# Splitting GpSimd's low-part subtractions into four pieces of 128x512

**Profiler page.** One profiled execution on the slowest core, in us unless ns is written; L12 is line 12 of the kernel. 1 busy time (PEld: TensorE's weight loads), 2 busy tenths in 40 slices (PEclk: granted clock), 3 DMA queues, 4 the chain that ended last, 5 costly groups with the idle time before them and its releaser, 6 DMA issues.

```text
span 1415.3 us, 16924 instructions
## 1 busy us (share of the span) xinstructions
PE 1281.5 (91%) x7166; PEld 679.7 (48%) x7166; DVE 418.6 (30%) x906; ACT 275.4 (19%) x497; POOL 130.1 (9%) x36
## 2 busy tenths in 40 slices
PE   4988898999899999899988999998979999999985
PEld 3977897878553433334333343433424433434321
DVE  4589588625441210111101010210101210102104
ACT  3345235551011111111111111111001111111101
POOL 2035474300400000000000000000000000000000
PEclk9999999889999999999999999999989999999998
DMA  8556223065679999999999999999976999999992
GB/s 276 127 127 147 92 90 120 7 183 166 251 287 386 392 417 418 416 416 417 418 418 418 413 366 417 419 417 415 411 293 268 418 418 414 400 412 418 418 418 89
DMA packets 113029, 453.42 MB, mean 320 GB/s; under 512 B 14456, under 2 KB 42360, under 8 KB 79512
## 3 DMA queue, kind: packets, MB, share of 16 engines
q1 hardware_dynamic: 112920, 451.94, 81.9%
HBM read 449.31 MB, written 2.62 MB: 319 GB/s over the span
## 4 chain that ended last, share of the span: by engine, by line
PE 58%; DMA 29%; DVE 6%; issue 3%; POOL 2%; ACT 2%; SPq 0%; DVEq 0%; ACTq 0%; POOLq 0%
DMA w1s<-w_dram 26%; PE bank L1345 17%; PE bank L1357 9%; PE bank L1420 4%; PE bank L1319 4%; PE bank L1748 3%; DMA raw_w<-w_in_dram 3%; PE bank L1554 2%; PE bank L1555 2%; PE bank L1556 2%; PE bank L1424 2%; PE bank L1756 2%; POOL w_lo L341 2%; PE bank L1291 2%; PE bank L1649 1%
## 5 line engine op out<-in xcount | busy, mean ns | idle before, releaser
L1345 PE MATMUL bank<-w1s,arena 128*64 128x512 f32 x1312 | 292.8, 595 | 22.3 <-DMA w1s<-w_dram 22.2
L963 DVE TENSOR_SCALAR arena<-bank 128x256 f32<-128x256 f32 x64 | 24.2, 420 | 803.9 <-PE bank L1345 660.9
L1345 PEld LDWEIGHTS bank<-w1s,arena 128*64 128x64 f32 x1312 | 92.2, 137 | 207.5 <-issue 157.4
L1554 PE MATMUL bank<-hT_hi,w_hi 128*128 128x256 f32 x416 | 124.7, 300 | 9.1 <-POOL w_lo L341 4.6
L573 ACT ACTIVATE arena<-arena 128x256 f32<-128x256 f32 x64 | 23.9, 416 | 520.7 <-DVE arena L963 520.7
L1345 PE MATMUL bank<-w1s,consts 128*64 128x512 f32 x480 | 107.2, 595 | 15.8 <-DMA w1s<-w_dram 15.8
L1555 PE MATMUL bank<-hT_lo,w_hi 128*128 128x256 f32 x416 | 121.3, 292 | 0.0
L1556 PE MATMUL bank<-hT_hi,w_lo 128*128 128x256 f32 x416 | 121.0, 291 | 0.0
L341 POOL TENSOR_TENSOR w_lo<-raw_w,w_hi 128x2048 fp32r<-128x2048 f32 x21 | 103.1, 4914 | 165.2 <-ACT w_hi L520 165.2
L1357 PE MATMUL bank<-gh,arena 128*64 128x512 f32 x512 | 114.1, 596 | 0.5 <-ACT arena L580 0.5
L1357 PE MATMUL bank<-w2s,arena 128*64 128x512 f32 x512 | 113.6, 595 | 0.0
(11 more groups left out here) (261 smaller groups left out, 1210.8 us busy)
## 6 DMA issues: line engine op xcount, KB each, us to landing
w1s<-w_dram SPq DMA_DIRECT2D x128, 2048.0 KB, 21.8
w2s<-w_dram SPq DMA_DIRECT2D x32, 2048.0 KB, 19.0
gh<-w_dram SPq DMA_DIRECT2D x32, 2048.0 KB, 17.9
raw_w<-w_in_dram SPq DMA_DIRECT2D x24, 1024.0 KB, 5.0
w1s<-wo_dram SPq DMA_DIRECT2D x2, 2048.0 KB, 15.1
lngb<-lnp_dram SPq DMA_DIRECT2D x3, 1024.0 KB, 6.7
raw_w<-w_in_dram SPq DMA_DIRECT2D x8, 256.0 KB, 4.3
w1s<-wb_dram SPq DMA_DIRECT2D x1, 2048.0 KB, 8.7
```

Source lines behind the costliest of these rows:

```text
L1345: ins = mm(o, lhsT=tokens(2 * j + k), rhs=w1s[:, s, 2048 * k + c:2048 * k + c + cols], start=False, stop=j == W1C - 1 and k == 1, skip_gro ...
L1554: mm(o, lhsT=hi[:, k, j], rhs=hT_hi[:, k, :], start=k == 0, stop=False)
```

**Timings so far.**

| what | before |
|---|---|
| median of the runs | 1416.8 us |
| profiled execution, its own time | 1417.23 us |
| span of the profile | 1415.3 us |
| PE busy | 1281.5 us (91%) |
| DVE busy | 418.6 us (30%) |
| ACT busy | 275.4 us (19%) |
| POOL busy | 130.1 us (9%), 36 instructions |
| POOL subtractions at L341 | 21, together 103.1 us, mean 4914 ns |
| DVE taps at L1093 | 120, together 79.1 us, mean 730 ns |
| mean granted clock of PE | 0.97 |

**Task.**

```python
h = layer_norm(x, ln_in_g, ln_in_b)                        # (256, 1024) float32
proj = h @ w_in                                            # one projection, 6920 columns
aq, ak, av, az, ab, aa, b_glu, cq, ck, cv, gate_logits = jnp.split(proj, ...)
# A: gated delta rule; B: depthwise convolution of width 31, layer norm, swish; C: window attention
mixed = gates[..., 0, :] * y_a + gates[..., 1, :] * y_b + gates[..., 2, :] * y_c
h = layer_norm(ALPHA * h + mixed @ w_out, ...)
h = layer_norm(ALPHA * h + moe_ffn(h, ...), ...)           # top 4 of 32 experts
```

**Modification.** Where GpSimd makes the low part, it now issues four subtractions of 128x512 one after the other, over two of the eight blocks of 256 columns each, in place of one of 128x2048. Only the first waits for the high part, and only the last signals that the low part is ready. The five subtractions on VectorE stay whole.

```diff
+        pool_engine = nc.gpsimd
+
         def low(eng, n):
             eng.wait_ge(sm["hi_ready"], n + 1)
-            eng.tensor_tensor(w_lo[:, n % SPLIT, :, :], raw_w[:, n % RAW, :].rearrange("p (k c) -> p k c", k=DC),
-                              w_hi[:, n % SPLIT, :, :], ALU.subtract).then_inc(lo_ready[n % SPLIT], 1)
+            pieces = 4 if eng is pool_engine else 1
+            for m in range(pieces):
+                k = slice(DC * m // pieces, DC * (m + 1) // pieces)
+                ins = eng.tensor_tensor(w_lo[:, n % SPLIT, k, :], raw_w[:, n % RAW, :].rearrange("p (k c) -> p k c", k=DC)[:, k, :],
+                                        w_hi[:, n % SPLIT, k, :], ALU.subtract)
+            ins.then_inc(lo_ready[n % SPLIT], 1)
```

**Forecast.** The mixer's chain was taken to run through PE and, for 25.7 us, five GpSimd subtractions. Terms 2.4 + 2.0 - 3.3 - 1.0 = +0.1 us, with perhaps 1 us from taps, gave 1416.0 us, range 1411.5 to 1420.5 us.

**Outcome.** The edit saved 0.56% of the run time.

Over 20 executions in the same sessions the kernel before took a median of 1419.03 us and the changed one 1412.24 us (1402.67 to 1419.1). The ratio is 0.9944, with a 95% interval of 0.9930 to 0.9958: about 0.56% faster, or 7.9 us. It is close to the ratio of the two means (1412.02 and 1419.78 us, 0.9945); the two medians alone give 0.9952, or 6.8 us.

The account below looks back on a forecast made before the run.

Parts of the forecast that it names:

- a sum of +0.1 us: Over the mixer's chain: 2.4 us fixed cost plus 2.0 us GpSimd waiting, less 3.3 us at L1158 and 1.0 us at L1115.
- perhaps 1 us of gain: In the mixer, taps that VectorE slips in between pieces bring its later steps forward, worth perhaps 1 us.
- two-input operations of VectorE wait for GpSimd's instruction and get in where it ends: In the mixer, VectorE waits out GpSimd's subtraction; with pieces of about 1.25 us the wait ends at the next piece.
- The list of stalls on the path: VectorE's waits in the mixer counted as shortened by splitting: L1158, about 3.3 us, and L1115, about 2.5 us.
- of which perhaps 1 reaches PE: At L1115, VectorE gets back about 2.5 us of waiting, and perhaps 1 us of it reaches PE.
- 3.3 us back at L1158, on the chain: At L1158, on four elements, 4.51 us beside 0.17 us, the shorter wait gives back about 3.3 us.
- About 4.4 us of longer subtractions on the chain: GpSimd's chained subtractions: 2.4 us fixed cost on five, plus 2 us waiting for VectorE on perhaps three.
- The rival, VectorE taking the path for taps at every boundary, 18 us: Queued taps cost about 1.2 us at three boundaries on five chained subtractions, giving 1431 us; slower by over 1%: chance 0.05.

**Why the prediction was wrong.**

The forecast was next to no change, 1416.0 us with a range of 1411.5 to 1420.5 us, as a sum of +0.1 us and perhaps 1 us of gain. The median was 1412.24 us against 1419.03 us before, ratio 0.9944 (0.9930 to 0.9958), 7.9 us faster. That the time fell inside the range is luck: the forecast started from 1416.8 us and left room for 5.3 us of gain, and over more executions the kernel before took 2.2 us longer than that. In what follows, half n is the n-th, counted from 0, of the 26 projections of 256 columns; the low part of its weights is one subtraction.

**The main cause.** VectorE's operations with two inputs in SBUF wait out a GpSimd instruction that started ahead of them, and at two places the path ran through such a wait: the end of the first layer norm (L893, 5.68 us in place of 1.42 us, against half 0) and a product ahead of the solve (L1115, 3.94 us in place of 0.69 us, against half 13). At a third, the pair of products behind it (L1131, L1137 in the changed kernel, against half 14), the wait was not there before but appears, at 6 us, when the one at half 13 alone is gone: the pair then took 7.48 us in place of 1.53 us. With the subtractions cut VectorE waits for one piece at most. With only the subtractions for halves 0, 1, 13 and 14 split the kernel took 0.9949 (0.9922 to 0.9975) of the time before, as much as with all 21 split. With halves 13 and 14 alone it took 0.9963 (0.9939 to 0.9987). With nothing split and GpSimd held until the layer norm was over it took 0.9969 (0.9950 to 0.9989).

Point by point:

- *That two-input operations of VectorE wait for GpSimd's instruction and get in where it ends* was right. The longest operation of L893 took 5014 ns before and the same line 1762 ns after. The Trainium skill, "SBUF — State Buffer", section "SBUF: two separate sides", says that VectorE and GpSimd take a shared pair of ports as an exclusive lock for a whole instruction; the trace agrees, and an operation with one input in PSUM (L1144) took 0.69 us three times beside a subtraction that ran from 206.70 to 211.30 us. But it is not two-input operations alone that wait: the scaling of four numbers, whose one tensor input lies in SBUF (L1159), took 1.22 us for 0.17 us beside the pieces.
- *The list of stalls on the path* was the step that failed. The prediction counted what splitting gives back at L1115 and L1158, read from the middle of the mixer. It did not have the layer norm's L893, whose 5.69 us for two operations stood on the chain at 16.37 us beside 1.42 us for the two before them. After the split VectorE's first subtraction starts 2.7 us earlier. With that stall alone avoided, by a wait and no split, the kernel gained 4.4 us (1.6 to 7.1 us).
- *"of which perhaps 1 reaches PE"* for L1115 was sized too small. PE's wait of 2.9 us behind it is gone, and from half 13 to half 14 GpSimd's schedule moved 2.5 us forward (starts at 137.13 and 152.57 us before, 135.23 and 148.21 us after), though half 13 itself became 2.7 us longer.
- *3.3 us back at L1158, on the chain*, was wrong. That operation did fall from 4.51 to 0.17 us, but the scaling of the same four numbers behind it took 1.22 us for 0.17 and the four taps behind that 4.59 us for 1.68, each of them waiting for a piece. From the start of the small operation to the next block of the attention it took 6.55 us before and 6.18 us after: 0.4 us were gained. A stall that is cut short at one operation is paid again by the next ones as long as GpSimd still has pieces to run.
- *About 4.4 us of longer subtractions on the chain*: the uncontended cost was right, 4.96 us for four pieces against 4.52 us, and the five on the chain became 6.9 us longer (25.7 to 32.6 us). Charging them in full was wrong: for half 13 the path ran through VectorE's release of PE. PE began the projection of half 12 only at 143.24 us, when the subtraction of half 13 was over (141.65 us), and needed half 13 about 8 us later.
- *The rival, VectorE taking the path for taps at every boundary, 18 us*, did not occur: the subtractions on the chain became 6.9 us longer and not 18. VectorE did get in at the borders, four taps in 4.59 us beside GpSimd's pieces, about one tap for each piece.

**Whether the parts add** is not settled. Taking the ratios times 1420 us, halves 0 and 1 alone gave 2.3 us and halves 13 and 14 alone 5.3 us, together 7.6 us, where the four in one kernel gave 7.2 us: these add. But halves 7 to 13 alone gave 2.1 us (interval of the change -5.5 to +1.3 us) and half 14 onward alone nothing (+1.4 us, -1.7 to +4.7 us), where all of them together gave 6.1 us (3.6 to 8.8 us), a difference no larger than its noise. For halves 13 and 14 the traces show why they need each other: with the stall at half 13 gone and half 14 whole, VectorE reached the pair of products 0.4 us behind GpSimd's start of half 14, where it had been 1.0 us ahead, and the pair took 7.48 us; with both split it took 3.05 us. The order at that pair also turned once without this, in a kernel with halves 0 and 1 alone split, where PE was granted the full clock just ahead of it (1.00 between 140 and 144 us, against 0.57 in a trace of the same program up to half 14, in which the pair kept its 1.53 us).

**What stays open** is the clock's share. The mean granted clock was 0.9724 over the 20 executions of the changed kernel and 0.9694 over 79 of the kernel before. A line fitted to time against clock over all kernels of this study, with a constant for each, has a slope of -1193 us per unit, and at equal clock leaves 4.3 us (3.1 to 5.5 us) of the 7.9 us between the two means. By the same fit, which pools the sessions and has intervals of about 1.5 us to either side, the kernels with halves 0 and 1 split and with GpSimd held gain 2.1 us each, halves 13 and 14 alone 2.3 us, all but halves 0 and 1 2.0 us, and halves 0, 1, 13 and 14 5.1 us; halves 7 to 13 alone and half 14 onward alone gain nothing. So by this fit each of the two stalls has a gain of its own that is not clock, of about equal size. The ten profiled executions show where clock enters: from the mean of the convolution to its variance it took 23.5 or 23.6 us in the four with a granted clock of 1.00 between 275 and 300 us and 26.5 or 26.6 us in the six with 0.86. Whether the higher clock follows from shorter waits of PE or is chance in part, no run separates: the fall was absent with halves 0, 1 and 14 split and present with 0, 1, 13 and 14, which gained more.

**What to carry to other kernels.**

Look on the timeline for an operation of VectorE that takes several times what the same line takes elsewhere, and at what GpSimd runs at that moment, over the whole span and at its start first. Where that operation is on the path, cut GpSimd's instruction there, or hold it until VectorE is through: here a wait of one line gave 4.4 us (1.6 to 7.1 us), and four split subtractions gave as much as 21 within the intervals. Judge such a repair with its neighbours, as a stall removed can shift VectorE against GpSimd and make a new one of 6 us, as that at half 13 did. Two traces of kernels that are the same up to that point differed in such an order, so one trace does not settle which change turned it.

**What the runs showed that was not expected.**

- Back-to-back operations of VectorE kept GpSimd out across their borders. Twelve L1069 taps from 107.20 us took 4.83 us, 0.40 us each, as when undisturbed, while a subtraction issued at 109.42 us took 7.01 us where the median is 4.59 us; in the changed kernel one piece of 128x512 took 5131 ns, where the median is 1297 ns.
- GpSimd gave way at its own borders all the same: beside the last of eight pieces that took 12.16 us together, VectorE's four taps took 4.59 us, one for each piece.
- Even an operation on 128x4 elements took 4.51 us beside GpSimd's subtraction (L1158, 0.17 us otherwise), and one on 128x512 elements 3.94 us (L1115, 0.69 us otherwise): the wait did not scale with the size of what waited.
